# A fourth DeltaNet tile in flight, in PSUM and SBUF that another stage has left

## What was changed

The eight PSUM banks are allotted as bf16 and viewed as f32 where that is wanted. While the DeltaNet runs, banks 6 and 7 become the two banks of a fourth set of buffers, and each tile's transposes use its own set's two banks. The fourth set's SBUF is put together from three places: the part of the first stage's scratch memory behind the tiles' q, k, v and gates, and what is left of the two arenas that hold the other sets. Up to four tiles are active, and a tile's set is its number modulo 4. All later buffers that take the same memory, those of `w_out`, `w_ff1` and `w_ff2` among them, also wait for the fourth set.

```diff
-            pbanks = [st.enter_context(nc.psum_tensor("pb%d" % i, [128, 512], F32)) for i in range(6)]
-            ptbs = [st.enter_context(nc.psum_tensor("ptb%d" % i, [128, 1024], BF16)) for i in range(2)]
+            banks_bf = [st.enter_context(nc.psum_tensor("bank%d" % i, [128, 1024], BF16))[:, :] for i in range(8)]
+            pbanks = [b.bitcast(F32) for b in banks_bf[0:6]]
+            ptbs = banks_bf[6:8]
...
             def gen_dn(tg, Bs):
                 T = tiles[tg]
-                PD = Bs["PD"]
+                PDr = Bs["PD"]
+
+                class _PDF:
+                    @staticmethod
+                    def take():
+                        ap, bf_ = PDr.take()
+                        return ap.bitcast(F32), bf_
+                PD = _PDF
+                PT = PDr
...
-            DNS = [make_dn_set(AR1, pbanks[0:2], "a"), make_dn_set(AR1, pbanks[2:4], "b"), make_dn_set(ABd, pbanks[4:6], "c")]
+            class MultiArena:
+                def __init__(self, arenas):
+                    self.arenas = arenas
+
+                def alloc(self, nbytes, dt=BF16):
+                    need = (nbytes + 63) // 64 * 64
+                    for a_ in self.arenas:
+                        if a_.cur + need <= a_.size:
+                            return a_.alloc(nbytes, dt)
+                    raise AssertionError("multi-arena overflow")
+
+            AA3 = Arena(arena_t, A_BASE + 12 * SEQ * 2 + NT * 16 * 4, AA.cur - (12 * SEQ * 2 + NT * 16 * 4))
+            DNS = [make_dn_set(AR1, banks_bf[0:2], "a"), make_dn_set(AR1, banks_bf[2:4], "b"), make_dn_set(ABd, banks_bf[4:6], "c")]
+            DNS.append(make_dn_set(MultiArena([AA3, AR1, ABd]), banks_bf[6:8], "d"))
...
+            alias_init(DNS[3]["PD"].bufs(), PT.bufs())
...
+            alias_init(set_d_bufs(), old_everything)
...
-                if nxt_tile < NT and len(active) < 3:
-                    active.append(gen_dn(nxt_tile, DNS[nxt_tile % 3]))
+                if nxt_tile < NT and len(active) < 4:
+                    active.append(gen_dn(nxt_tile, DNS[nxt_tile % 4]))
                     nxt_tile += 1
...
+            alias_init(PT.bufs(), DNS[3]["PD"].bufs())
-            alias_init(woutB, sum([r.bufs() for r in dn_rings(DNS[2])], []) + [wst2B] + bstB + XN.bufs() + hTB)
+            alias_init(woutB, sum([r.bufs() for r in dn_rings(DNS[2])], []) + [wst2B] + bstB + XN.bufs() + hTB + set_d_bufs())
...
-            alias_init(ff2B, r1_bufs_now())
+            alias_init(ff2B, r1_bufs_now() + set_d_bufs())
```

More of the change, by code:

```diff
@@ L918, in make_dn_set @@
                     GREP=ring_of(ar, 1, 2048, F32, "grep" + tag), BT=ring_of(ar, 3, 1024, BF16, "bt" + tag),
-                    PD=Ring([pb[:, :] for pb in pd], "pbd" + tag, bank=True))
+                    PD=Ring([pb for pb in pd], "pbd" + tag, bank=True))
                 for nm, n in (("Am", 1), ("attT", 1), ("qeT", 1), ("ke", 1), ("kdec", 1), ("X", 1), ("W", 1), ("Bk", 2),
@@ L935, in build_program @@
                 alias_init(DNS[i]["PD"].bufs(), PBA.bufs())
+            alias_init(DNS[3]["PD"].bufs(), PT.bufs())
+            old_everything = (winB + sum([r.bufs() for r in allA2_rings + allA_rings], []) + haloB + halo2B + hTB + bsx_bufs
+                              + [wst2B] + bstB)
+            set_d_bufs = lambda: sum([r.bufs() for r in dn_rings(DNS[3])], [])
+            alias_init(set_d_bufs(), old_everything)
             MEMSET("pool", Sst, 0.0, wr=[SstB])
@@ L963, in build_program @@
             ff1B = [Buf("ff1_%d" % i) for i in range(8)]
-            allA = (haloB + halo2B + hTB + gateB + [b for q in qkvB_all for b in q] + sum([r.bufs() for r in allA_rings], []))
+            allA = (haloB + halo2B + hTB + gateB + [b for q in qkvB_all for b in q] + sum([r.bufs() for r in allA_rings], [])
+                    + set_d_bufs())
             alias_init(ff1B, allA)
@@ L1002, in build_program @@
             newB = XB_.bufs() + XN2.bufs() + [b for i in h2Bs for r in i for b in r] + [b for r in hidB for b in r] + BCOL.bufs() + RTMP.bufs()
-            alias_init(newB, woutB + B0_bufs + sum([r.bufs() for r in dn_rings(DNS[2])], []))
+            alias_init(newB, woutB + B0_bufs + sum([r.bufs() for r in dn_rings(DNS[2])], []) + set_d_bufs())
             def y_view(tg):
```

## The computation

```python
t_inv = lax.linalg.triangular_solve(m + eye, jnp.broadcast_to(eye, m.shape),
                                    left_side=True, lower=True, unit_diagonal=True)
u = jnp.einsum('nbhij,nbhjd->nbhid', t_inv, v_beta)
w = jnp.einsum('nbhij,nbhjd->nbhid', t_inv, k_beta * jnp.exp(g_cum)[..., None])
attn = jnp.einsum('nbhid,nbhjd->nbhij', q, k) * decay

def step(state, inp):
    q_c, k_c, u_c, w_c, a_c, g_c = inp
    v_new = u_c - jnp.einsum('bhcd,bhde->bhce', w_c, state)
    o_c = (jnp.einsum('bhcd,bhde->bhce', q_c * jnp.exp(g_c)[..., None], state)
           + jnp.einsum('bhij,bhje->bhie', a_c, v_new))
    g_last = g_c[..., -1]
    k_dec = k_c * jnp.exp(g_last[..., None] - g_c)[..., None]
    state = (state * jnp.exp(g_last)[..., None, None]
             + jnp.einsum('bhcd,bhce->bhde', k_dec, v_new))
    return state, o_c
...
y = jnp.concatenate([o_dn, y_sc], axis=-1) @ w_out
```

## Where the time went without the edit

| what | value |
|---|---|
| time, median of 2 runs | 1997.8 us (1974.83 and 2020.77) |
| the profiled execution, its own time | 1977.09 us |
| its span on the slowest core | 1975.4 us |
| busy share of the span: PE, DVE, ACT | 57%, 43%, 40% |
| chain that ended last: PE, DVE, ACT, issue, DMA | 38%, 25%, 16%, 15%, 5% |
| the f32 products at the start of three tiles, in one piece of the chain | 8.04 us, x36 |
| a load of `w_out`, from issue to landing (2 of them) | 12.9 us, median |
| a load of `w_ff`, from issue to landing (16 of them) | 43.3 us, median |
| first norm of the MLP, up to its first products | from 1330.53 to 1384.68 us |

### Its profile

How to read it: one execution, slowest core, us unless ns; L and a number is a source line. 1 busy time by engine, 2 the same in 40 slices (tenths; PEclk the granted TensorE clock), 3 DMA queues, 4 the chain that set the end, 5 groups by cost and what they waited for, 6 DMA issues and landing times.

```text
span 1975.4 us, 31224 instructions; the slowest of 8 cores (1966.3 to 1975.4 us)
## 1 busy us (share of the span) xinstructions
PE 1130.3 (57%) x8736; PEld 772.0 (39%) x8736; DVE 853.5 (43%) x2069; ACT 799.3 (40%) x2291; POOL 105.3 (5%) x315
## 2 busy tenths in 40 slices
PE   0352642643625454544444453673988878878787
PEld 0241431422413343434444443332544545545454
DVE  0545635636537353535353533233344343343433
ACT  0546456455464234343434343234232333332322
POOL 2101101101102000000000001100000000000000
PEclk9875866866757668686859595696989999899998
DMA  8921101102101100000000006980010010110100
GB/s 122 169 38 35 22 22 43 23 22 43 23 22 33 22 1 1 1 1 1 1 1 1 1 2 92 158 138 39 1 44 16 28 44 12 33 44 1 43 22 22
DMA packets 44633, 68.61 MB, mean 35 GB/s; under 512 B 2992, under 2 KB 33200, under 8 KB 44464
## 3 DMA queue, kind: packets, MB, share of 16 engines
q0 software_dynamic: 34384, 38.82, 13.7%
q1 hardware_dynamic: 10080, 27.80, 4.4%
HBM read 97.03 MB, written 8.39 MB: 53 GB/s over the span
## 4 chain that ended last, share of the span: by engine, by line
PE 38%; DVE 25%; ACT 16%; issue 15%; DMA 5%; DVEq 1%; ACTq 1%; POOL 0%; SPq 0%; POOLq 0%
PE pb L266 36%; ACT arena L279 14%; DVE arena L291 10%; DVE arena L282 10%; DMA arena<-x 2%; ACT arena L295 2%; PE ptb L269 2%; DVE arena L286 2%; DMA arena<-w_ada 1%; DVEq L169 1%; DVE pb L291 1%; DVE arena L288 1%; ACTq L169 1%; DVE arena L297 1%; DMA arena<-dn_dt_bias 1%
## 5 line engine op out<-in xcount | busy, mean ns | idle before, releaser
L266 PE MATMUL pb<-arena 128*128 128x256 bf16 (+5 forms) x8288 | 1084.7, 290 | 589.5 <-ACT arena L279 270.7
L266 PEld LDWEIGHTS pb<-arena 128*128 128x128 bf16 (+1 forms) x8288 | 733.7, 109 | 934.7 <-issue 733.5
L282 DVE TENSOR_TENSOR arena<-arena 128x128 bf16<-128x128 f32 (+7 forms) x901 | 317.5, 367 | 389.4 <-ACT arena L279 343.9
L279 ACT ACTIVATE arena<-arena 128x256 f32<-128x256 f32 (+7 forms) x818 | 330.3, 414 | 252.8 <-DVE arena L282 174.1
L279 ACT ACTIVATE arena<-pb 128x128 f32<-128x128 f32 (+4 forms) x736 | 212.1, 326 | 486.1 <-PE pb L266 260.9
L291 DVE SCALAR_TENSOR_TENSOR arena<-arena 128x256 f32<-128x256 f32 (+3 forms) x452 | 213.9, 473 | 105.8 <-ACT arena L279 59.3
L269 PE MATMUL ptb<-arena 128*128 128x128 bf16 x448 | 51.7, 284 | 243.1 <-ACT arena L279 207.4
L295 ACT CAST arena<-pb 128x512 bf16<-128x512 f32 x224 | 121.5, 589 | 155.8 <-PE pb L266 155.8
L282 DVE TENSOR_TENSOR arena<-pb,arena 128x512 bf16<-128x512 f32 (+4 forms) x172 | 92.4, 562 | 175.1 <-ACT arena L279 128.2
L291 DVE SCALAR_TENSOR_TENSOR arena<-pb,arena 128x512 bf16<-128x512 f32 x112 | 77.4, 691 | 167.5 <-PE pb L266 167.5
L269 PEld LDWEIGHTS ptb<-arena 128*128 128x128 bf16 x448 | 40.2, 129 | 255.7 <-issue 255.4
(11 more groups left out here) (15 smaller groups left out, 65.0 us busy)
## 6 DMA issues: line engine op xcount, KB each, us to landing
arena<-x SPq DMA_DIRECT2D x32, 512.0 KB, 4.0
arena<-w_ff POOLq DMA_DIRECT2D x16, 1024.0 KB, 43.3
arena<-w_ada POOLq DMA_DIRECT2D x12, 1024.0 KB, 10.8
out<-arena SPq DMA_DIRECT2D x16, 512.0 KB, 2.9
arena<-w_in POOLq DMA_DIRECT2D x6, 1024.0 KB, 43.5
arena<-w_out POOLq DMA_DIRECT2D x2, 1024.0 KB, 12.9
arena<-w_in POOLq DMA_DIRECT2D x1, 1040.0 KB, 43.9
arena<-b_ada SPq DMA_DIRECT2D x4, 256.0 KB, 5.7
```

The lines of the kernel that those rows point to most:

```text
L266: S.op("pe", lambda e: e.matmul(out, lhsT=lhsT, rhs=rhs, start=start, stop=stop), rd, wr)
L279: S.op("act", lambda e: e.activation(out=out, in_=in_, func=func, **kw), rd, wr)
L282: S.op(eng, lambda e: e.tensor_tensor(out=out, in0=in0, in1=in1, op=op), rd, wr)
```

## On the chip

Change in run time: -3.3%.

| | before | after |
|---|---|---|
| median, us | 1975.83 (10 runs) | 1911.39 (11 runs) |
| ratio of undisturbed runs | | 0.9668, 95% interval 0.9637 to 0.9699 |
| profiled execution, its own time / span, us | 1977.09 / 1975.4 | 1913.45 / 1911.6 |

The change makes the kernel 64 us faster, 3.3%. All medians here are over all runs of a kernel, the ratios over its undisturbed runs alone; the earlier median of two, 1997.8 us, held a disturbed run, and the undisturbed ones lie near 1975.

The account below looks back on a forecast made before the run. DeltaNet was taken as bound by a chain through the active tiles, no engine full. Four groups take 512 us against 563, 51 less; 19 given back, net 32 from 1975: 1943 us, between 1920 and 1970.

Parts of the forecast that it names:

- The fourth tile's cost in a group: DeltaNet, group of four tiles: takes about 128 us where a group of three recurs after 102.6 us.
- 6.4 us for VectorE: Before a group's levels: VectorE is full, 19.11 of 20 us for three tiles, so a fourth adds 6.4 us.
- handing on the state: DeltaNet, state passed from tile to tile: grows with every tile, 8.0 us more for the fourth.
- the tile's start: DeltaNet, start of the fourth tile: some 4 us more, from 8.04 us of products for three tiles.
- the levels: DeltaNet's levels: two of four tiles share one VectorE wait; a level takes 7.2 us instead of 6.2, 7 us for seven.
- 2.06 us per tile: DeltaNet's levels: pieces of the chain through the active tiles follow each other at 2.06 us per tile and level.
- The lone tile: DeltaNet's end: sixteen tiles are five groups and one tile alone, ending at about 1260 us; four groups of four remove it.
- What is given back: Behind the DeltaNet: later weight loads return 19 us; the output projection waits 12.9 us for landing, some 3 for scaling.
- the MLP's late weights: MLP: its weights load later, but the projection and first norm cover them, save perhaps 3 us.
- That only the lone tile's removal counts: Rival on the DeltaNet: the gain is only the lone sixteenth tile, since 16 = 5 x 3 + 1 but 4 x 4.
- That the new places in memory help: Rival on the DeltaNet: transposes in their own set's banks make the gain; three tiles there would take 1910 to 1950 us.
- The forecast's own way to a slower kernel: DeltaNet and MLP: levels keep 2.06 us per tile, a group takes 135 us, late weights cost some 30 us: 1998 us.

## Looking back

### Why the prediction was wrong: the fourth tile costs less, and the lone one more, than it said

The forecast was 1943 us, between 1920 and 1970; the kernel takes 1911.39, below the range. The direction was right, and so was the account of what the change does. Two terms of the sum were mis-sized, both in the same direction.

**The main cause.** Four tiles in flight replace five groups of three and one lone tile by four groups of four, and a group grows by far less than a tile's share. From its first group to its end the DeltaNet stage took 555.4 us and takes 467.8, 87.6 us less. With the sixteenth tile left out and three in flight it took 497.8 us: so 57.6 us are what the lone tile alone had cost, and 30.0 us come from sixteen tiles in four groups being quicker than fifteen in five. Counted by groups, a group of three and the lone tile fall away, 102.5 + 57.6 = 160.1 us; in return three groups grow from 102.5 to 121.6 us, and the last, which starts no successor, from 87.8 us (497.8 - 4 x 102.5) to 103.0 (467.8 - 3 x 121.6): 72.5 us for four more tiles. These parts add up to the 87.6 by construction, and single ones are good to some 2 us: the trace with fifteen tiles has 103.0 us per group, and 85.8 for the last. The stage starts 1.6 us later after the change and about 22 us are given back behind it, so the span is 63.8 us shorter.

**The fourth tile's cost in a group: the step that failed.** The forecast added 6.4 us for VectorE, 8.0 for handing on the state, 4 for the tile's start and 7 for the levels, 25.4 us in all. Measured are 19.1 us, and 15.2 in the last group: 72.5 us for the four, where the forecast had 101.6, so 29 us of the error. One group before and one after, cut by the chain's first long piece of products in the levels and the first and last of the state's x11 pieces, show where:

```profile
822.02 2.30 PE pb L266 x20
...
868.29 0.79 PE pb L266 x11
...
883.76 1.35 PE pb L266 x11
...
924.25 2.30 PE pb L266 x20
```

```profile
848.58 3.16 PE bank L266 x28
...
896.57 1.35 PE bank L266 x11
...
921.60 1.34 PE bank L266 x11
...
971.28 4.39 PE bank L266 x44
```

| part of a group | three, us | four, us | more | forecast |
|---|---|---|---|---|
| seven levels | 46.3 | 48.0 | 1.7 | 7 |
| handing on the state | 15.5 | 25.0 | 9.6 | 8.0 |
| all else, to the next levels | 40.5 | 49.7 | 9.2 | 10.4 |

The levels are the term that was off. The forecast put a level of four tiles at 7.2 us, as one wait for VectorE in four would be shared; it is 6.7, and the whole stretch grows by 1.7 us in this pair, which as a whole grows by 20.5. Over all groups the stretch takes 46.3 to 46.9 us with three tiles and 46.1 to 48.2 with four, 0.7 us more in the mean: with 7 forecast for each of four groups, that is some 25 of the 29 us. TensorE went from one wait per tile and level, 0.76 us each (12.2 us in 16), to nine waits for ScalarE in 33 us, in which by 6.7 us per level some 20 tile-levels pass: 0.48 us for each.

**Why the levels take a fourth tile nearly for free.** They were bound by latency that the schedule itself made, not by an engine: TensorE was busy 20.42 of 32.5 us in the levels with three tiles. When a wait is recorded here, the signal is put on the last instruction that the awaited engine has been given so far. So VectorE's step for one tile waited for another tile's products, TensorE waited for VectorE, and the round began again. With every wait of the stage on the instruction that is needed, and still three tiles, a level fell from 6.2 to 3.74 us and the kernel from 1976.69 to 1868.13 us. With such waits the fourth tile is worth only 25 us (1843.36 us, four groups then take as long as five of three, about 410 us), and a level costs 1.19 us per tile against 1.25: it adds nothing once TensorE is full there. The forecast saw this chain, and read its 2.06 us per tile as a price that each tile pays nearly in full; it was a chain with idle time for another tile's work in it. The page "PSUM — Partial Sum Buffer" of the Trainium skill (section "Engine vs sequencer instructions") says that matmuls start and complete in program order. A wait on a later matmul then covers the earlier ones too, but it also waits for the later one: in the trace VectorE's step starts 0.16 us after the end of the 16 products ahead of it (840.69 + 1.07, then 841.92), which by the program are another tile's. No run here tests the order of completion itself. What the later waits of the stage cost together is the 108.6 us between 1976.69 and 1868.13.

**The lone tile.** The forecast had it, unsaid, at some 50 us: its 563 us for the stage less five full groups, although the last group takes 87.8. With its work left out, and three tiles in flight, the stage shortens by 57.6 us: 8 us of the error, which with the 29 makes up the 37 between the 51 us that the forecast took off the stage and the 87.6 measured. The trace of before also shows what a level costs a tile alone, in its chain of waits, then in the busy times of that stretch with the clock (the third number from the end):

```profile
1221.63 1.88 PE pb L266 x16
1226.45 1.88 PE pb L266 x16
```

```profile
1216.00:1250.00 34.00, 16.75 (x137) 13.45 (x138) 4.84 (x7) 8.10 (x15) 6.74 (x8) 0.50 1.06 142
```

That is 4.82 us per level, at a granted clock of 0.50, against 6.2 for three tiles and 6.7 for four at 1.00. So a level's length was far from proportional to the number of tiles already before the change, the lower clock aside.

**What is given back: nearly right.** The weights of the output projection, w_out, had been loaded while the lone tile ran; now they are loaded behind the stage. The forecast gave back 12.9 us for their landing, 3 for their scaling and 3 more for the MLP's late weights. The chain shows 17.09 us of w_out's load, and the projection's first product 19.5 us after the stage's end, against 0.2 before. From there to the MLP's first products it is 127.7 us (1321.10 - 1193.40) against 124.5 (1384.68 - 1260.16), 3.2 more; the load of x that the first norm waits for takes 8.34 us on the chain instead of 4.40, with the weights still coming in (the DMA engines' busy share is 1.06 in these 8.4 us, 0.68 in the 4.4 before). That is some 22.5 us in all, against 19.

**Rivals.** That only the lone tile's removal counts: with the sixteenth tile left out the old kernel takes 1941.40 us, and the changed one does all sixteen in 1911.39, 30 us less. So the lone tile's place is the larger part of the gain, and not all of it. That the new places in memory help: with three tiles in them the kernel takes 1993.94 us, 0.75% more than before by the undisturbed runs, so they cost about 15 us there, which the fourth tile pays back. The forecast's own way to a slower kernel, a level at 2.06 us for each tile and the MLP held up by 30 us, did not come: the level is 1.67 us for each tile, and the hold-up is 3.2 us.

### What to carry to other kernels

Where no engine is full, another tile in flight costs a group mainly the work of the parts that are serial or full (here 9.6 + 9.2 of 20.5 us), so price it part by part, and give a latency chain with idle gaps little or nothing; then count the groups, a lone last one included. Before buying tiles with PSUM and SBUF, look at what the waits are set on: a chain in which one tile's step starts right at the end of another tile's work, with no data between them, is the schedule's, and here setting every wait on what is needed was worth 108.6 us, against 64 for the fourth tile. Loads that had hidden under a straggler come to light when it goes.

### What the runs showed of the hardware that was not expected

- The granted clock did not suffer from the short waits: in the levels of the kernel before it was 1.00, the upper level of 2.4 GHz, though TensorE stood still 0.76 us before each piece and was busy 20.42 of 32.5 us. It fell to 0.50, 1.2 GHz, where VectorE alone was full (790.6 to 804.5 us with three tiles and exact waits, TensorE busy 2.88 of 13.90 us).
- With exact waits 360 products of 128x128 ran in 22.44 us, 62 ns each, and 504 in 29.91 us, 59 ns each, with their weight loads beside them (24.83 us of load beside 25.68 us of product).
- The page "TensorE: Matmul & The Clock Gate" of the Trainium skill (section "The cost: per-tile semaphore tail") has the semaphore increments of matmuls that are packed into tiles of the array follow each other, at 26.3 ns apiece by its fit, and sees a gain in one increment on the last one. No run here shows that tail by itself; the kernels with waits on more instructions were 108.6 and, by 1911.39 - 1843.36, 68 us faster.
